# S5 outputs on one core: kernel tables stationary, chunks moving, and features brought to the partitions through DRAM

## The chip, the cores and the metric

One core of a Trainium2 chip runs the whole program in one launch. The metric is device time in microseconds. The profile comes from one further execution of the same program. Engines are named as in the profile: PE multiplies (PEld loads its stationary operand), DVE is the vector engine, ACT the scalar engine, POOL the general one, and SP issues most DMAs. A number such as L1950 is a line of the kernel.

## The reference, cut to what matters

Two layers with a mixture of experts behind each run over 512 prompt tokens and 64 sample tokens. The change lies in layer 1, an S5 layer: 64 channel groups of 16 channels, each with 64 complex states, and a GLU behind them.

```python
def _s5_scan(u, s0_re, s0_im, a_re, a_im, b_re, b_im, c_re, c_im, d, log_dt):
    ...
    A_bar = jnp.exp(dt * A)
    B_bar = ((A_bar - 1.0) / A)[..., None] * (b_re.astype(F32) + 1j * b_im.astype(F32))
    ...
    def step(s, ub):
        bu = jnp.einsum('gpc,blgc->blgp', B_bar, ub.astype(jnp.complex64))
        states = _linear_scan(jnp.broadcast_to(A_bar, bu.shape), bu, s)
        y = jnp.einsum('gcp,blgp->blgc', Cm, states).real
        return states[:, -1], y
    ...
    y = jnp.moveaxis(y, 0, 1).reshape(Bn, T, S5_WIDTH) + d.astype(F32) * uf

def _s5_mixer(x, ...):
    u = x @ w_in
    y, s_re, s_im = _s5_scan(u, ...)
    z = jax.nn.gelu(y).astype(x.dtype) @ w_out
    val, gate = jnp.split(z, 2, axis=-1)
    return val * jax.nn.sigmoid(gate), s_re, s_im
```

## The kernel before

All arithmetic is fp32. Large products split each operand into a rounded part hi (ACT) and a rest lo (DVE) and add three matmuls (`mm3`, L2554 to L2556).

The S5 layer works on chunks of CL = 8 tokens: NC_P = 64 chunks of the prompt, NC_S = 8 of the sample, NCH = 72 together. Two channel groups make a pair (PAIRS = 32), one in partitions 0 to 63, the other in 64 to 127. The steps are these.

1. `u_product`: u = x @ w_in, copied to `ub`, written to DRAM (`u_d`) and read back as `ut`, where the partitions are (token in the chunk, channel of the group) and the free dimensions are group and chunk.
2. `x_products`: what each chunk adds to the state, copied by ACT (`x_in`) into `zst`, whose slot s holds the state ahead of chunk s. Slots 0 to 64 are the prompt's, S_AT = 68 is the sample's initial state, and 69 to 76 follow.
3. PE multiplies the tables of C and powers of the pole (`ox`, built by DVE) with B into the kernel matrix `ksb`; 32 DMAs place it shifted in `mm_`, 16 for each half of the groups (semaphores s5_m0, s5_m1).
4. DVE scans: `join` in two levels, 16 sequential steps over every fourth slot (`Z_STEPS`), then `between(c)` for a quarter of the pairs each, which fills the slots in between and increments `z_done`.
5. `pad_states(c)`: ACT copies a quarter of `zst` into `spad`, zero outside the group's half of the partitions, with chunks contiguous.
6. `outputs(i)`, 8 rounds of 8 groups. The chunks are stationary (72 columns of `ut` or `spad`), the tables move (128 columns of `mm_` or `ox`):

```python
out = ps[0:NCH, 2 * (i % 2) + j // 4, P * (j % 4):P * (j % 4) + P]
te.matmul(out, ut[:, g_, :], mm_[:, g_, :], start=True, stop=False)
for ri in range(2):
    ins = te.matmul(out, spad[(i // 2) % 2][:, ri, pair % QP, b, :], ox[:, ri, 1:CL + 1, pair, :],
                    start=False, stop=(ri == 1))
```

   The result has chunks in partitions. ACT applies gelu into `ych`, PE transposes it (`outputs_t`), ACT and DVE split it into `yt_hi` and `yt_lo` (`y_hi`; the loop over `yth_s5`). In the queues a round's transposes stand behind the next round's products.
7. `token_major`: z = y @ w_out for five tiles of 120 tokens (the last 96), in two phases of two 512-column halves, all of `yt` against w_out pieces 2 to 5. A half of a tile is 24 matmuls. ACT's sigmoid and DVE's two operations (the GLU, added to `xtok`) free the PSUM banks for the next tile but one.

Each w_out piece is a 2 MB DMA (`load(c)`), split by `hi(c)` and `lo(c)`. `raw_of` says where it lands: before, piece 2 on `zst`'s place, the others in raw[0] and raw[1], which `ut` and `mm_` still occupy until the last output product; so `load(3)` waits for `y_mm` 8. Four of the five tiles of x lie in DRAM (`x_d`) while their place in SBUF holds tables.

All queues are written out by hand: each engine runs its own list in order and waits on semaphores.

Of the kernel before, what the change touches and what calls it, by code (L numbers as in the profile page):

```python
# [4 lines left out]
F32 = mybir.dt.float32  # L5
# [54 lines left out]
def stream_kernel(nc, a, o):  # L60

    with ExitStack() as ctx:
# [503 lines left out]
        def experts_sp(sp_, l, table=None):  # L566
# [481 lines left out]
        SPAD_N = 4 * 2 * QP * 2 * NCH  # L1048
        HOLE_AT = UT_AT + G * NCH * 4
        SPAD_AT = [Z_AT + SLOTS_Z * 2 * PAIRS * 4, HOLE_AT]  # L1050
        W_AT = SPAD_AT[0] + SPAD_N
        END_AT = W_AT + PAIRS * 2 * P * 4
        PF_AT = RAW_AT[1] + 4 * CHUNK - 2048
        ub_at = YT_AT + 8192
        Y2_AT = ub_at + G * NCH * 4
        zst = at("s5_z", [P, SLOTS_Z, 2, PAIRS], Z_AT)
        ut = at("s5_ut", [P, G, NCH], UT_AT)
        spad = [at(f"s5_spad{i}", [P, 2, QP, 2, NCH], SPAD_AT[i]) for i in range(2)]
        QT = PAIRS // 4
        SPILLED = 4  # L1060
# [3 lines left out]
        assert HOLE_AT + 12288 <= PF_AT and SPAD_AT[1] + SPAD_N <= PF_AT and Y2_AT + 8192 + 512 <= XTOK_AT  # L1064
# [3 lines left out]
        ub = at("s5_u", [P, KT, CL, NCH], ub_at)  # L1068
# [3 lines left out]
        ox = at("s5_o", [P, 2, CL + 1, PAIRS, GC], FT_AT)  # L1072
# [57 lines left out]
        pf = at("s5_pf", [P, 2, CL, PAIRS], PF_AT)  # L1130
# [14 lines left out]
        ych = [at(f"s5_y{i}", [P, CL, P], x_at) for i, x_at in enumerate((w_tmp0_at, w_tmp0_at + 4 * CL * P))]  # L1145
# [5 lines left out]
        raw_slot = [1, 0, 0, 1, 0, 1]  # L1151
        raw_z = at("raw_z", [P, CHUNK], Z_AT)
        raw_of = [raw[1], raw[0], raw_z, raw[1], raw[0], raw[1]]
        assert 4 * CHUNK <= SPAD_AT[0] - Z_AT
        u_d = nc.dram_tensor("u_d", (KT, P, CL, NCH), F32, kind="Internal").ap()
# [18 lines left out]
        PAR_A = PAR_TAB + 16 * 5  # L1174
        PAR_OUT = PAR_A + 16 * SPILLED
        PAR_BACK = PAR_OUT + 16 * SPILLED
# [22 lines left out]
        def s5_sp(sp_):  # L1199
# [37 lines left out]
            table(pf[:].rearrange("p r s a -> p (r s a)"), "pf", "pf")  # L1237
# [6 lines left out]
            sp_.wait_ge(s("x_split"), 2 * NT)  # L1244
            c_rows(0, "re")
            c_rows(1, "im")
            for m in range(KT):
                u_store(m)
                if m == 5:
                    u_load(0)  # L1250
# [3 lines left out]
            sp_.wait_ge(s("s5_fill"), 16)  # L1254
            sp_.wait_ge(s("o_c"), 2 * O_TURNS)
            sp_.wait_ge(s("s5a"), 8)
            for i in range(SPILLED):
                sp_.dma_start(xtok[0:TILES[i][1], i, :], x_d[P * i:P * i + TILES[i][1]]).then_inc(s("s5_par"), 16)

            sp_.wait_ge(s("m_zero"), 2)  # L1260
# [7 lines left out]
            sp_.wait_ge(s("stf"), 1)  # L1268
# [3 lines left out]
            sp_.wait_ge(s("spad"), PAIRS // QP)  # L1272
            load(2)
            sp_.wait_ge(s("y_mm"), 8)
            load(3)
            sp_.wait_ge(s("w_landed0"), count[0] + 32)
# [7 lines left out]
        def o_turn(t):  # L1284
# [6 lines left out]
            return ox[:, r_, 1:CL + 1, pairs], (c_of(ct), p_of(0)), (c_of(ctn), p_of(1))  # L1291
# [10 lines left out]

        def o_done_no(t):
            return 2 * t + 3 if t < O_TURNS - 1 else 2 * O_TURNS

        def s5_pool(pool):
            g = nc.gpsimd
            pool.wait_ge(s("w_m"), W_ALL)
# [20 lines left out]
            pool.wait_ge(s("o_c"), 2 * O_TURNS)  # L1329
            for i in range(2):  # L1330
                g.memset(spad[i][:], 0.0).then_inc(s("s5_pool"), 1)
            ln_gains_after(pool)

        def ln_gains_after(pool):
            pool.wait_ge(s("yt_s5"), 8)
            ln_gains_pool(pool, "mix1")
# [31 lines left out]
        def s5_act(act):  # L1368
# [14 lines left out]
            def u_out(i):  # L1383
# [4 lines left out]
                sa.activation(ub[:, m, :, n2 * half:n2 * half + n2],  # L1388
                              ps[:, i % 4, 0:HALF].rearrange("p (n s) -> p s n", s=CL), ACT.Copy).then_inc(s("ub"), 1)
# [22 lines left out]
            sa.activation(ox[:, :, 0], ct[:], ACT.Copy).then_inc(s("s5a"), 1)  # L1412
# [10 lines left out]
            def x_in(quarter):  # L1423
                for i in range(4 * quarter, 4 * quarter + 4):
                    act.wait_ge(s("x_done"), i + 1)
                    for ri in range(2):
                        for sl, n0, n1 in ((1, 0, NC_P), (S_AT - NC_P + 1, NC_P, NCH)):
                            ins = sa.activation(zst[:, n0 + sl:n1 + sl, ri, 2 * i:2 * i + 2],
                                                ps[:, 5 + i % 2, 0:4 * NCH].rearrange("p (r a n) -> p r n a", r=2, a=2)[:, ri, n0:n1],
                                                ACT.Copy)  # L1430
# [20 lines left out]
            act.wait_ge(s("s5_pool"), 6)  # L1451
            act.wait_ge(s("s5_pt"), 3)
            sa.activation(stf[0:PAIRS].rearrange("p a b -> p (a b)"), ps[0:PAIRS, 0, :], ACT.Copy).then_inc(s("stf"), 1)

            def pad_states(c):
                act.wait_ge(s("z_done"), Z_STEPS + c + 1)
                if c >= 2:
                    act.wait_ge(s("y_mm"), 2 * (c - 1))
                for b in range(2):
                    r_ = slice(64 * b, 64 * b + 64)  # L1460
                    for n0, n1, sl in ((0, NC_P, 0), (NC_P, NCH, S_AT - NC_P)):
                        ins = sa.activation(spad[c % 2][r_, :, :, b, n0:n1],
                                            zst[r_, n0 + sl:n1 + sl, :, QP * c:QP * c + QP].rearrange("p n r a -> p r a n"),
                                            ACT.Copy)
# [1274 lines left out]
```

## Time and profile before

| what | value |
|---|---|
| three runs | 1405.02, 1407.22, 1411.2 us; median 1407.22 |
| the profiled execution, its own time | 1409.71 us |
| its span, first to last instruction | 1408.2 us |
| granted clock of PE, mean over the span | 0.927 of full speed |
| busy in the span: PE, DVE, ACT, POOL | 88%, 70%, 50%, 9% |
| share of PE in the chain that ended last | 75%; DVE 14%, DMA 4%, ACT 2% |

The profile shows one execution, so sums over its rows are compared with that execution's own 1409.71 us. Times of events count from the span's start. "x8" is a count of instructions. An fp32 matmul appears as two instructions, one for each pass. "Idle before" is how long the engine stood still before a row, with what released it.

### The profile page before, as it was taken

The page shows a single profiled execution, that of the slowest core. Times are in us where ns is not written, and L with a number is a line of the kernel's source. Part 1 is how long each engine was busy: PE and PEld are TensorE (multiplying, and loading weights), DVE is VectorE, ACT ScalarE, POOL GpSimd, SP SyncE. Part 2 cuts the span into 40 slices and gives each one's busy share as a digit, 9 for nine tenths or more (in the row PEclk, how much of TensorE's full clock was granted, in tenths as well). Part 3 has the DMA queues.
Part 4 walks back from the last instruction along what each step waited for, and adds up shares of the span by engine and source line. Part 5 has one row for each costly group of instructions (what it writes and reads, how often), then busy time and mean ns, then how long its engine had stood idle before and what let it go on. Part 6 is the DMA issues. An engine that isn't in the chain of part 4 may idle for free.

```text
span 1408.2 us, 17515 instructions
## 1 busy us (share of the span) xinstructions
PE 1236.4 (88%) x6913; PEld 966.1 (69%) x6913; DVE 991.6 (70%) x1057; ACT 706.8 (50%) x637; POOL 127.1 (9%) x190
## 2 busy tenths in 40 slices
PE   5899999699889999999369737899978999999975
PEld 5898889477467777777259627777845777777752
DVE  5895564776848888888598895423465688887857
ACT  4562322311448777777321716512353877777750
POOL 2001000000310000000400110000004000000012
PEclk9999999599899999999769968999989999999997
DMA  9622110161689999998733690531048799999937
GB/s 259 234 69 66 56 66 7 21 219 66 236 310 366 406 378 399 390 383 311 234 90 127 91 114 3 210 121 60 1 180 317 285 400 401 396 389 393 379 105 198
DMA packets 90063, 307.57 MB, mean 218 GB/s; under 512 B 32120, under 2 KB 50164, under 8 KB 77588
## 3 DMA queue, kind: packets, MB, share of 16 engines
q1 hardware_dynamic: 74260, 252.59, 50.7%
q0 software_dynamic: 15744, 54.18, 12.2%
q8 instruction: 39, 0.64, 0.2%
q14 instruction: 20, 0.16, 0.0%
HBM read 267.49 MB, written 36.90 MB: 216 GB/s over the span
## 4 chain that ended last, share of the span: by engine, by line
PE 75%; DVE 14%; DMA 4%; issue 2%; ACT 2%; POOL 1%; SPq 0%; DVEq 0%; ACTq 0%; POOLq 0%
PE ps L2554 20%; PE ps L2556 20%; PE ps L2555 20%; PE ps L823 2%; PE ps L1950 2%; PE ps L848 2%; DMA raw<-in_w_in_ab 1%; DMA ygat<-yg,slot 1%; PE ps L2667 1%; PE ps L1948 1%; DVE hf L2446 1%; PE ps L867 1%; PE ps L2665 1%; PE ps L2634 1%; DVE s_jtmp L1739 1%
## 5 line engine op out<-in xcount | busy, mean ns | idle before, releaser
L755 DVE TENSOR_TENSOR wlo<-raw,whi 128x4096 fp32r<-128x4096 f32 x92 | 405.6, 4423 | 119.2 <-ACT whi L658 118.6
L658 ACT ACTIVATE whi<-raw 128x4096 fp32r<-128x4096 f32 x92 | 333.3, 3627 | 48.1 <-PE ps L2556 20.4
L2554 PE MATMUL ps<-whi,xet_lo 128*96 128x512 f32 x528 | 212.9, 403 | 8.5 <-issue 8.3
L2556 PE MATMUL ps<-whi,xet_hi 128*96 128x512 f32 x528 | 209.3, 396 | 0.0
L2555 PE MATMUL ps<-wlo,xet_hi 128*96 128x512 f32 x528 | 209.0, 396 | 0.0
L2554 PE MATMUL ps<-ft_hi,wlo 128*128 128x288 f32 x512 | 158.7, 310 | 4.9 <-DVE wlo L2296 3.5
L2555 PE MATMUL ps<-ft_lo,whi 128*128 128x288 f32 x512 | 155.3, 303 | 0.0
L2556 PE MATMUL ps<-ft_hi,whi 128*128 128x288 f32 x512 | 154.9, 303 | 0.0
L2554 PEld LDWEIGHTS ps<-whi,xet_lo 128*96 128x96 f32 x528 | 87.2, 165 | 47.8 <-issue 13.7
L2556 PEld LDWEIGHTS ps<-whi,xet_hi 128*96 128x96 f32 x528 | 85.9, 163 | 37.2
L2555 PEld LDWEIGHTS ps<-wlo,xet_hi 128*96 128x96 f32 x528 | 86.1, 163 | 35.2 <-issue 1.1
L2554 PE MATMUL ps<-whi,yt_lo 128*120 128x512 f32 (+1 forms) x240 | 97.0, 404 | 13.8 <-DVE yt_lo L2491 7.8
L2554 PEld LDWEIGHTS ps<-ft_hi,wlo 128*128 128x128 f32 x512 | 100.9, 197 | 7.0 <-issue 4.3
L2555 PEld LDWEIGHTS ps<-ft_lo,whi 128*128 128x128 f32 x512 | 100.8, 197 | 0.3
L2556 PEld LDWEIGHTS ps<-ft_hi,whi 128*128 128x128 f32 x512 | 100.4, 196 | 0.0
L2554 PE MATMUL ps<-whi,ht_lo 128*96 128x512 f32 x240 | 96.4, 402 | 0.0
L2555 PE MATMUL ps<-wlo,yt_hi 128*120 128x512 f32 (+1 forms) x240 | 95.5, 398 | 0.0
L2556 PE MATMUL ps<-whi,yt_hi 128*120 128x512 f32 (+1 forms) x240 | 95.4, 397 | 0.0
L2556 PE MATMUL ps<-whi,ht_hi 128*96 128x512 f32 x240 | 94.8, 395 | 0.0
L2555 PE MATMUL ps<-wlo,ht_hi 128*96 128x512 f32 x240 | 94.6, 394 | 0.0
L2554 PEld LDWEIGHTS ps<-whi,yt_lo 128*120 128x120 f32 (+1 forms) x240 | 43.4, 181 | 27.5 <-DVE yt_lo L2491 8.6
L1804 DVE TENSOR_TENSOR sg<-sg,ps 120x512 f32<-120x512 f32 (+1 forms) x10 | 6.9, 686 | 69.4 <-ACT sg L1505 69.4
(456 smaller groups left out, 1959.4 us busy)
## 6 DMA issues: line engine op xcount, KB each, us to landing
raw<-in_moe_w_gate SPq DMA_DIRECT2D x32, 2048.0 KB, 9.4
raw<-in_moe_w_up SPq DMA_DIRECT2D x32, 2048.0 KB, 9.6
raw<-in_moe_w_down SPq DMA_DIRECT2D x32, 2048.0 KB, 11.3
yg<-ysb POOLq DMA_DIRECT2D x32, 384.0 KB, 8.9
xe<-xg POOLq DMA_DIRECT2D x28, 384.0 KB, 7.7
raw<-in_w_in_ab SPq DMA_DIRECT2D x16, 512.0 KB, 6.8
xg<-zeros POOLq DMA_DIRECT2D x4, 1536.0 KB, 13.6
raw<-in_w_out_s SPq DMA_DIRECT2D x3, 2048.0 KB, 11.0
```

Of the source, the lines that this page charges most:

```text
L658: sa.activation(whi[q][:], raw[home][:], ACT.Copy).then_inc(s(f"hi{q}" + L), 1)
L755: v.tensor_tensor(wlo[q][:], raw[home][:], whi[q][:].bitcast(F32), ALU.subtract).then_inc(s(f"lo{q}" + L), 1)
L823: ins = te.matmul(ps[0:CAP, 2 + half, :], onehot[e][0:n, i, :], xtok[0:n, i, 512 * half:512 * half + 512], start=(i == 0), stop=(i == NT - 1))
L848: ins = te.transpose(ps[:, 4 + k // 4, P * (k % 4):P * (k % 4) + CAP], xe[0:CAP, k:D:KT], ident[0:CAP, 0:CAP])
L867: ins = te.transpose(ps[:, 6, P * k:P * k + CAP], hx[0:CAP, k:F_EXP:4], ident[0:CAP, 0:CAP])
L1739: ins = tt(jtmp[:, k, 0:n], src, poles[lv][:, k, :, pairs].rearrange("p (x r) a -> p x r a", x=1).to_broadcast([P, n, 2, QP]), M)
L1948: te.matmul(out, ut[:, g_, :], mm_[:, g_, :], start=True, stop=False)
L1950: ins = te.matmul(out, spad[(i // 2) % 2][:, ri, pair % QP, b, :], ox[:, ri, 1:CL + 1, pair, :], start=False, stop=(ri == 1))
L2446: link(v.reciprocal(f_[:], hp[:]))
L2554: te.matmul(out, l_lo, r_hi, start=first, stop=False)
L2555: te.matmul(out, l_hi, r_lo, start=False, stop=False)
L2556: return te.matmul(out, l_hi, r_hi, start=False, stop=last)
```

## The change

The 8 rounds of outputs turn their operands round: the tables `mm_` and `ox` are stationary, 128 columns, and the chunks move, NCZ = 76 columns (72 chunks and the 4 slots between prompt and sample). `zst` itself moves, so the padded copies go. `chunk_products` (with the kernel matrix) of rounds 0 to 2 stand ahead of PE's wait for the scan's end; `state_products` follow each quarter's `between`. The result has (token in the chunk, channel) in partitions, so gelu's output goes to DRAM (`y_d`) in eight stores per pair of rounds and comes back with features in partitions as `yraw`, from which `y_hi` and `y_lo` split it. The DMAs of the kernel matrix are first in SP's queue after `ut`; the five spilled tiles of x come back after `lo(2)`; piece 2 of w_out lands on xtok's place, pieces 3 to 5 in raw[0], raw[1], raw[0]; the table `pf` moves to the fifth tile's place. PE does the first halves of tiles 0 and 1 before their second halves. The gate weights of layer 1's first expert wait for `lo(5)`.

```diff
-                sp_.wait_ge(s("lo_done"), (9 + q, 20 + 2 * q)[l])
+                sp_.wait_ge(s("lo_done"), (9 + q, 22)[l])
...
+        NCZ = S_AT + NC_S
+        chunk_cols = ((0, NC_P, 0), (NC_P, NCH, S_AT - NC_P))
...
-        ox = at("s5_o", [P, 2, CL + 1, PAIRS, GC], FT_AT)
+        ox = at("s5_o", [P, 2, PAIRS, CL + 1, GC], FT_AT)
...
-        raw_of = [raw[1], raw[0], raw_z, raw[1], raw[0], raw[1]]
+        raw_x = at("raw_x", [P, CHUNK], XTOK_AT)
+        raw_of = [raw[1], raw[0], raw_x, raw[0], raw[1], raw[0]]
...
+            def y_store(b):
+                sp_.wait_ge(s("y_gelu"), 2 * b + 2)
+                rows = y_d[2 * b:2 * b + 2].rearrange("m (g c) s n -> s c (m g) n", c=GC)
+                for st in range(CL):
+                    sp_.dma_start(rows[st], ych[b % 3][GC * st:GC * st + GC].rearrange("p m g n -> p (m g) n")
+                                  ).then_inc(s(f"y_out{b % 2}"), 16)
+
+            def y_load(b):
+                sp_.wait_ge(s(f"y_out{b % 2}"), 16 * CL * (b // 2 + 1))
+                if b:
+                    sp_.wait_ge(s("yt_raw"), 16 * b)
+                sp_.dma_start(yraw[b][:].rearrange("p m s n -> p m (s n)"),
+                              y_d[2 * b:2 * b + 2].rearrange("m p s n -> p m (s n)")).then_inc(s("yt_raw"), 16)
+
+            y_store(0)
+            for b in range(1, 4):
+                y_store(b)
+                y_load(b - 1)
+            y_load(3)
             sp_.wait_ge(s("y_mm"), 8)
             load(3)
-            sp_.wait_ge(s("w_landed0"), count[0] + 32)
+            sp_.wait_ge(s("lo_done"), s5_split(2, 1))
+            for i in range(SPILLED):
+                sp_.dma_start(xtok[0:TILES[i][1], i, :], x_d[P * i:P * i + TILES[i][1]]).then_inc(s("s5_par"), 16)
+            sp_.wait_ge(s("ytl_s5"), 8)
             load(4)
             load(5)
...
-            pad_states(0)
-            pad_states(1)
-            for i in range(8):
+            for i in range(6):
                 y_gelu(i)
-                if i in (1, 3):
-                    pad_states(2 + i // 2)
-                if i:
-                    y_hi(i - 1)
-            y_hi(7)
+            y_hi(0)
+            y_hi(1)
+            y_gelu(6)
+            y_gelu(7)
+            y_hi(2)
+            y_hi(3)
             hi(2)
+            for i in range(4, 8):
+                y_hi(i)
             hi(3)
             hi(4)
...
+            between(3)
...
+            for i in range(4):
+                y_lo(i)
             lo(2)
+            for i in range(4, 8):
+                y_lo(i)
             lo(3)
             lo(4)
...
+            def chunk_products(i):
+                if i % 4 == 0:
+                    pe.wait_ge(s(f"s5_m{i // 4}"), 16 * 16)
+                if i >= 4:
+                    pe.wait_ge(s("y_gelu"), i - 3)
+                for j in range(8):
+                    te.matmul(y_out_of(i, j), mm_[:, 8 * i + j, :], ut[:, 8 * i + j, :], start=(j < 2), stop=False)
+
+            def state_products(i):
+                pe.wait_ge(s("z_done"), Z_STEPS + i // 2 + 1)
+                for j in range(4):
+                    pair = 4 * i + j
+                    for ri in range(2):
+                        for b in range(2):
+                            r_ = slice(64 * b, 64 * b + 64)
+                            ins = te.matmul(y_out_of(i, 2 * j + b), ox[r_, ri, pair, 1:CL + 1, :].rearrange("p s c -> p (s c)"), zst[r_, 0:NCZ, ri, pair],
+                                            start=False, stop=(j == 3 and ri == 1))
+                ins.then_inc(s("y_mm"), 1)
...
+                    if j == 0:
+                        token_major(0, 0, (1, 2), 2, halves_=(0,))
+                        token_major(1, 1, (1, 2), 2, halves_=(0,))
```

On PE, at the end of the scan, the queue before has the transposes of the final states, and then one group's kernel-matrix product and its two state products in turn:

```order
L1931 MATMUL ps<-ident,s_z 32x128 [waits z_done]
L1931 MATMUL ps<-ident,s_z 32x128 x3
L1948 MATMUL ps<-s_m,s_ut 72x128 [waits x_in,s5_m0,s5_drain,spad,stf,o_c]
L1950 MATMUL ps<-s_o,s_spad_181 72x128 x2
L1948 MATMUL ps<-s_m,s_ut 72x128
```

At the same place it now has:

```order
L1962 MATMUL ps<-s_ut,s_m 128x76 [waits x_in,s5_m0,s5_drain,o_c]
L1962 MATMUL ps<-s_ut,s_m 128x76 x23
L1982 MATMUL ps<-ident,s_z 32x128 [waits z_done]
L1982 MATMUL ps<-ident,s_z 32x128 x3
L1971 MATMUL ps<-s_z,s_o 128x76 [waits z_done]
L1971 MATMUL ps<-s_z,s_o 128x76 x15
```

Twenty-four kernel-matrix products moved ahead of the wait for the scan, and no wait for padded copies is left.

On SP, from the last DMA of the kernel matrix to the gate weights, the queue before has:

```order
L1265 DMA s_m<-s_k 16x16x16 x2
L1270 DMA out_p_s_re<-s_stf 32x128 [waits stf]
...
L1204 DMA raw_z<-in_w_out_s 128x8x512 [waits lo_done,spad]
L1204 DMA raw_50<-in_w_out_s 128x8x512 [waits lo_done,y_mm]
L1204 DMA raw_49<-in_w_out_s 128x8x512 [waits lo_done,w_landed0]
L1204 DMA raw_50<-in_w_out_s 128x8x512 [waits lo_done]
```

Now it has (raw_49 is raw[0], raw_50 is raw[1]):

```order
L1207 DMA raw_x<-in_w_out_s 128x8x512 [waits s5a,lo_done,o_c,s5_fill]
L1273 DMA out_p_s_re<-s_stf 32x128 [waits s5a]
...
L1279 DMA y_d<-s_y_249 16x16x72 [waits y_gelu]
L1279 DMA y_d<-s_y_249 16x16x72 x7
L1286 DMA s_yraw_183<-y_d 128x2x576 [waits yt_raw,y_out0]
L1286 DMA s_yraw_184<-y_d 128x2x576 [waits yt_raw,y_out1]
L1207 DMA raw_49<-in_w_out_s 128x8x512 [waits lo_done,y_mm]
L1298 DMA xtok<-x_d 120x1024 [waits lo_done]
L1298 DMA xtok<-x_d 120x1024 x3
L1298 DMA xtok<-x_d 96x1024
L1207 DMA raw_50<-in_w_out_s 128x8x512 [waits lo_done,ytl_s5]
```

Piece 2 of w_out moved ahead of everything, and piece 3 now stands behind 32 stores and 4 loads of y.

## Rows read from the trace of the kernel before

**Rows 1.** Windows: busy us and count per engine, PEclk, DMA share, GB/s.

```profile
842.00:852.00 10.00, 1.04 (x4) 0.43 (x4) 9.55 (x18) 5.03 (x5) 0.00 (x0) 0.50 0.03 7
...
914.00:1028.00 114.00, 113.78 (x540) 89.12 (x539) 40.38 (x48) 29.32 (x30) 0.00 (x0) 1.00 0.16 59
```

**Rows 2.** The chain that ended last: start us, us, what.

```profile
847.55 2.25 ACT s_spad L1462 x2
...
897.96 0.44 PE ps L1950 x4
898.61 0.45 PE ps L1950 x4
899.08 10.98 DMA raw<-in_w_out_s
910.08 1.92 ACT whi L1346
912.03 2.30 DVE wlo L1517
914.37 0.49 PE ps L2554
...
916.26 0.24 PE ps L2555
...
964.13 0.23 PE ps L2556
```

**Rows 3.** Timeline of PE at the first half of tile 0: start, length, idle before.

```profile
906.72 0.75 PE L2554 MATMUL ps<-whi,yt_lo 128*120 128x512 f32 x1 [5.78 <-DVE wlo L1517]
```

**Rows 4.** Timeline of DVE: end of the third between; the last y_lo.

```profile
856.91 0.79 DVE L1743 TENSOR_TENSOR s_z<-s_z,s_jtmp 128x608 f32<-128x608 f32 x1
...
901.31 2.44 DVE L1787 TENSOR_TENSOR yt_lo<-ps,yt_hi 128x288 fp32r<-128x288 f32 x4 [4.49 <-ACT yt_hi L1481]
```

**Rows 5.** Groups of PE, 760 to 915: count, busy us, mean ns, idle before.

```profile
L1950 PE MATMUL ps<-s_o,s_spad 128*72 128x128 f32 x256 | 39.5, 278 | 0.0
```

**Rows 6.** Timeline of PE in layer 0: products over 64 of 128 rows.

```profile
218.11 1.16 PE L2642 MATMUL ps<-vtok,ktok 64*128 64x128 f32 x16
225.75 0.43 PE L2667 MATMUL ps<-sc,vtok 64*128 64x64 f32 x2
226.11 0.43 PE L2665 MATMUL ps<-ha_q,srn 128*128 128x64 f32 x2
```

**Rows 7.** Groups of ACT, 760 to 1015.

```profile
L1462 ACT ACTIVATE s_spad<-s_z 64x1024 f32<-64x1024 f32 x8 | 15.9, 1990 | 4.7 <-DVE s_z L1743 4.7
...
L1481 ACT ACTIVATE yt_hi<-ps 128x288 fp32r<-128x288 f32 x16 | 9.6, 721 | 0.0
L1473 ACT ACTIVATE s_y<-ps 72x512 f32<-72x512 f32 x16 | 8.7, 593 | 16.3 <-PE ps L1950 16.3
...
L1412 ACT ACTIVATE s_o<-s_ct 128x1024 f32<-128x1024 f32 x1 | 1.0, 1047 | 0.0
```

**Rows 8.** Groups of weight loads: every eighth element (experts), contiguous (S5).

```profile
L848 PEld LDWEIGHTS ps<-ident,xe 96*128 96x128 f32 x24 | 3.1, 202 | 0.3
...
L1829 PEld LDWEIGHTS ps<-ident,xtok 120*128 120x128 f32 x8 | 0.9, 141 | 0.0
```

**Rows 9.** Timeline of SP's DMA issues.

```profile
739.05 3.67 SPq L1242 DMA_DIRECT2D x_d<-xtok  x4
...
772.20 5.62 SPq L1230 DMA_DIRECT2D s_ut<-u_d  x8
...
814.48 23.29 SPq L1265 DMA_DIRECT2D s_m<-s_k  x32
```

**Rows 10.** DMA issues, 700 to 960: count, KB each, median us to landing.

```profile
raw<-in_w_out_s SPq DMA_DIRECT2D x3, 2048.0 KB, 11.0
u_d<-s_u SPq DMA_DIRECT2D x8, 288.0 KB, 2.4
...
s_ut<-u_d SPq DMA_DIRECT2D x16, 72.0 KB, 5.0
```

More of the change, by code:

```diff
@@ L1252, in s5_sp @@
             u_load(2)
[L1254 to L1260, printed above, removed]
+            sp_.wait_ge(s("m_zero"), 3)
             for half in range(2):
@@ L1411, in s5_act @@
             act.wait_ge(s("s5a"), 6)
[L1412 removed]
+            sa.activation(ox[:, :, :, 0, :], ct[:], ACT.Copy).then_inc(s("s5a"), 1)
             def w_out_of_psum(quarter):
@@ L1449, in s5_act @@
                               ACT.Copy).then_inc(s("s5_drain"), 1)
-            act.wait_ge(s("s5_pool"), 6)
             act.wait_ge(s("s5_pt"), 3)
[L1453 to L1464, printed above, removed]
-                ins.then_inc(s("spad"), 1)
+            sa.activation(stf[0:PAIRS].rearrange("p a b -> p (a b)"), ps[0:PAIRS, 0, :], ACT.Copy).then_inc(s("s5a"), 1)
@@ L1467, in y_gelu @@
             def y_gelu(i):
                 act.wait_ge(s("y_mm"), i + 1)
[L1470 to L1475 removed]
+                if i == 6:
+                    act.wait_ge(s("y_out0"), 16 * CL)
@@ L1476, in y_gelu @@
+                for n0, n1, gap in chunk_cols:
+                    ins = sa.activation(ych[(i // 2) % 3][:, i % 2, :, n0:n1].rearrange("p (g b) n -> p b g n", b=2),
+                                        y_banks(i)[:, :, :, n0 + gap:n1 + gap], ACT.Gelu_apprx_tanh)
                 ins.then_inc(s("y_gelu"), 1)
             def y_hi(i):
-                act.wait_ge(s("yt_s5"), i + 1)
-                for hb_ in range(2):
-                    ins = sa.activation(yt_hi[:, i, :].rearrange("p (n t) -> p t n", t=CL)[:, 4 * hb_:4 * hb_ + 4, :],
-                                        ps[:, 4 + 2 * (i % 2) + hb_, 0:4 * NCH].rearrange("p (t n) -> p t n", n=NCH), ACT.Copy)
@@ L1849, in u_product, with token_major @@
                 ins.then_inc(s("y"), 1)
-            def token_major(i, j, slots, first_chunk, route=False):
+            def token_major(i, j, slots, first_chunk, route=False, halves_=(0, 1)):
                 t0, n = TILES[i]
-                for half in range(2):
+                for half in halves_:
                     if half and route:
@@ L1925, in s5_pe, with y_out_of @@
                         ins = te.matmul(ps[0:2 * GC, 3 + i % 2, P * j:P * j + P], bd[:, ri, pair, :],
-                                        ox[:, ri, 0:CL, pair, :], start=(ri == 0), stop=(ri == 1))
+                                        ox[:, ri, pair, 0:CL, :].rearrange("p s c -> p (s c)"), start=(ri == 0), stop=(ri == 1))
                 ins.then_inc(s("s5_fill"), 1)
+            def y_out_of(i, j):
+                return ps[:, y_bank(i) + j % 2, NCZ * (j // 2):NCZ * (j // 2) + NCZ]
+            def chunk_products(i):
[15 more added lines that the diff above has]
+                ins.then_inc(s("y_mm"), 1)
+            pe.wait_ge(s("o_c"), 2 * O_TURNS)
+            pe.wait_ge(s("s5_drain"), 16 + 8)
+            pe.wait_ge(s("x_in"), 16)
+            for i in range(3):
+                chunk_products(i)
             pe.wait_ge(s("z_done"), Z_STEPS)
```

153 lines of the change are left out of this document (68 added, 85 removed).

## The prediction

> **What bounds the kernel now.** I read the windows first, to find out which part of the S5 layer still waits on TensorE. From 914 to 1028 it does nothing else: 113.78 us of matmuls in 114 us, clock 1.00; from 842 to 852 it worked 1.04 us of 10, at 0.50 of the clock, which is 1.2 GHz [rows 1]. So whatever the change does has to act ahead of 914, and PE then carries any shift unchanged to the end of the layer; the router and the experts behind it start from PE's last product.
>
> The chain of waits says what stands ahead of 914 [rows 2]. ACT's padded copies begin at 847.55; PE's output matmuls follow and end at 899.06; only then is the buffer of `ut` free for the next piece of `w_out`, whose DMA takes 10.98 us; hi (1.92) and lo (2.30) of its first half come next, and at 914.37 PE starts on it. PE had begun the first half of tile 0 at 906.72, after 5.78 us idle [rows 3], so that half took 7.4 us (cold at first); a warm one is 24 matmuls at 0.23 to 0.24 us [rows 2], 5.6 us. The point to compare is "two half tiles done": before, 914.37 + 5.6 = 920.0.
>
> DVE sets the beginning: the third `between` ends at 857.70 [rows 4], the first released the copies at 847.55, so each costs 5.08 us and the scan ended at 842.47.
>
> **The change part by part.** All clock times below are on the trace of before.
>
> *Products.* The old `outputs` had 8 rounds of 24 fp32 matmuls, two passes each (256 passes stand for the 128 state matmuls) [rows 5]; six passes of 128 columns repeat every 0.65 us, 0.109 each [rows 2]. The new rounds have 16 passes over 128 rows and 32 over 64 rows, all with 76 columns moving. A full pass is then 76/128 of 0.109, 0.065 us: 1.04 us for the 16. For the half-height ones the nearest row is the layer-0 product of the same kind, 64 rows, halves alternating: 16 passes of 128 columns in 1.16 us, 0.07 each [rows 6], so the halves overlap. Bounds for 76 columns: 0.042 (that row scaled) and 0.065 (no overlap at all). I take 0.06, near the upper one, since 128 stationary columns are still loaded for each: 1.9 us. Going from half-height to full-height passes also costs: the alternating pairs in layer 0 start 0.36 us apart [rows 6] where two 64-column passes would need 0.11, so 0.25 per switch, two a round, 0.5 us. A round is 3.45 us, between 2.4 and 3.6.
>
> The unknown is that the moving operand is now `zst` itself, every 64th element (256 bytes apart). No matmul of before moves such a tile. Two rows bound it. ACT's copy of those very slices takes 1990 ns against 1047 ns for a contiguous one of the same length [rows 7]: almost twice. TensorE's own strided read, of weights at every 8th element, takes 202 ns against 141 ns [rows 8]: some 0.5 ns more per column, and an fp32 pass, at 0.85 ns a column, leaves room for that. I take the engine's own row: no extra cost. The Trainium skill speaks against it: "Advanced Engine Details and Errata", SBUF Cachelines, says that accesses that touch a new 16-byte line each time are penalised; both rows agree in kind, and by the rule at ACT's size the sum would be that of the second rival.
>
> *When.* `chunk_products` 0 to 2 need the first 16 DMAs of the kernel matrix. SP issued all 32 in 23.29 us from 814.48 [rows 9], 0.73 each; the first half is out at 826 and lands 5 us later [rows 10]. Three rounds at 1.2 GHz are 6.3 us, 831 to 837.5: hidden by the scan. Uncovered they would cost 3 us. The first two state rounds start at 847.6, cold: 3.8 + 2.1 us, to 853.5. With 3.45 a round after that and chunk 3 still to do, the pairs 2 and 3 end near 859, 4 and 5 near 866, and 6 and 7 (DVE's fourth `between` ends at 862.8, earlier) near 873. The padded copies, 2 x 1.99 us for each quarter, are gone from ACT [rows 7]; the new gelu, 512 and 64 elements, is some 0.85 us by the old one's 593 ns.
>
> *The way through DRAM.* It replaces the PE transposes. Per pair of rounds SP issues 8 stores of 16x16 rows of 288 bytes, then one load of 576 KB. The mirror image is in the trace: eight `ut` loads took SP 5.62 us [rows 9], and 72 KB ones of exactly these rows land after 5.0 us [rows 10]. I use 5.7 and 5.0. The load has 2304-byte rows; 288 KB of them, in the other direction, took 2.4 us [rows 10], so 2.4 to 4.8, taken as 4.5. Going through SP's program in order:
> stores 0: 854.4 to 860.1, landed 865; stores 1: to 865.8; load 0: 866, landed 871. Stores 2: 866.8 to 872.5; load 1: landed 877. ACT's queue holds the two `y_hi` of load 0 ahead of gelu 6 and 7; y_hi with its strided writes is 1.2 us (two of 721 ns that overlapped [rows 7]), so these gelus end at 875. Stores 3: 875 to 881, landed 886; load 2: landed 886; load 3, which waits for stores 3: 886.3 to 890.8. y_hi twice, 2.4, and the last y_lo (two took 2.44 in four pieces [rows 4]), 1.2: **all of y is there at 894**.
>
> *After it.* PE does the first half of tiles 0 and 1: 7.4 + 5.6 = 13.0 us, to 907. The second `w_out` piece is issued behind load 3, at 887; with 11.0 us to land [rows 10] and 1.92 + 2.30 [rows 2] its first half is ready at 902: hidden by those 13 us, with 5 to spare. The fourth piece's lo stands on DVE ahead of tile 0's GLU, and PE's third tile waits for that at 918; by the same prices, behind the five `xtok` rows that return, lo is done between 912 and 918. I count 0, at worst 2.
>
> *Edits at nothing.* The fifth spilled tile and the later `pf` table delay SP around 739 to 743 [rows 9] by some 1 us; DVE reads pf only after PE's last u product, and SP has waits for `ub` in between that take the delay up. The gap columns lengthen `ut` by 4 in 72. The extra pieces of `u_out` lie on ACT while PE multiplies. POOL's memsets leave a queue nobody waits for. The gate weights of layer 1 load later, but are read only after PE's last product.
>
> Sum: 920.0 - 907.0 = **13.0 us less**. The profiled execution took 1409.71 (span 1408.2 and 1.5 around it), which gives 1396.7; the median of the three runs, 1407.22, is 2.5 below it: **1394.2**.
>
> **The rivals.**
> *Slower: the stores.* One store batch is 2048 rows of 288 bytes, 128 for each of 16 engines; at the pace of the `s_m` rows (16 an engine in 0.73 us [rows 9]) an engine needs at most 46 ns a row. Nothing in the trace writes rows that short to DRAM. With batch time B the last of y comes at 854.4 + 4B + 11 (receipt 3, load 4.5, split 3.6) once the stores and not ACT or SP set the pace; the gain is gone at B = 10.4 (81 ns a row) and a 0.5% loss, 7 us, is reached at 12.1 (95 ns). At three times 46 ns B is 17.7: y at 936, 29 us more, 1436. For it: SBUF-to-SBUF and DRAM-to-SBUF rows tell nothing of DRAM writes. Against: 2304-byte rows went out to DRAM in 2.4 us [rows 10]. The Trainium skill, "DMA: Bandwidth & Descriptors", Specifications, says that under 512 bytes an engine reads, modifies and writes; no run here shows it yet.
>
> *No change: strided moving reads at ACT's rate.* A half-height pass takes 0.123 (0.065 by 1990 over 1047), a round 5.5 us; eight of them from 847.6, with 2 more while cold and 3 hidden, end near 890, y is there at 910, the two halves at 923: 3 us more, 1410. Were the halves to overlap fully, it would be half of that and nothing lost.
>
> *Less than forecast: the second piece of w_out, or the returning x, is late.* They share the queue with loads 2 and 3. If lo is ready at 912 instead of 902, 5 us of the 13 go: 1399.
>
> **How the numbers follow.** A difference of 0.5%, 7 us, is what a measurement here can tell. Forecast (7 to 21 us less; 21 if SP's 32 stores run without a pause, y at 886): 0.70. Late w_out (2 to 8 less): 0.08. Strided reads (6 less to 6 more): 0.12. Slow stores: 0.10. Faster 0.70 and a third of the late case, 0.73; same 0.17; slower 0.10. The range runs from 1386, SP without a pause, to 1407, which holds the late case and half of the strided one.
>
> **What would show it.** Right: chunk products of 0 to 2 under the scan; pace of the state passes near 0.06 us; last state product near 873; last y_lo near 894; no PE pause after that; PE's last product of the layer 13 us earlier. The prediction falls if stores land more than 8 us after issue, if state passes take 0.12, or if PE waits for lo in its first four half tiles.

## The result and the profile after

The changed kernel takes 1421.34 us (median of 9 runs, 1416.54 to 1426.15) against 1410.84 us of the kernel before in the same measurement: ratio 1.0075, 95% interval 1.0061 to 1.009. It is slower by three quarters of a per cent where 1394.2 was forecast. A ratio leaves out runs that took over 1.5% longer than the fastest run of the same kernel. The profiled execution took 1419.67 us, its span is 1418.1.

Up to the end of the scan the two traces agree: the first transposes of the scan's last states (L1982) start at 842.78, those of before (L1931) at 842.48. In the other kernels' traces they start between 840.27 and 845.62, so times of two kernels are compared from there on. The windows of the changed kernel, columns as in [rows 1], show where they part:

```profile
842.00:852.00 10.00, 5.17 (x42) 4.57 (x44) 9.55 (x18) 2.26 (x3) 0.00 (x0) 0.50 0.58 211
847.00:895.00 48.00, 46.79 (x336) 45.21 (x336) 17.84 (x27) 7.53 (x17) 0.00 (x0) 0.50 0.31 66
895.00:914.00 19.00, 0.00 (x0) 0.00 (x0) 11.40 (x8) 10.62 (x10) 2.65 (x4) 0.50 0.86 248
...
939.00:1037.00 98.00, 97.85 (x474) 76.87 (x474) 32.20 (x44) 23.82 (x27) 0.00 (x0) 1.00 0.11 43
```

PE multiplies without a gap from 847.9 to 894.7, and its clock stays at 0.50 (1.2 GHz) all that time; the weight loads (second number) are as busy as the products. Then it stands still for 19 us and is busy for the rest of the layer, as before. The timeline of PE gives the pace (x48 is three rounds of kernel-matrix products, x64 two rounds of state products):

```profile
830.12 10.49 PE L1962 MATMUL ps<-s_ut,s_m 128*128 128x76 f32 x48 [8.35 <-DMA s_m<-s_k]
842.78 1.04 PE L1982 MATMUL ps<-ident,s_z 128*32 128x128 f32 x4 [2.16 <-DVE s_z L1790]
847.87 7.11 PE L1971 MATMUL ps<-s_z,s_o 64*128 64x76 f32 x64 [4.05 <-DVE s_z L1764]
...
865.58 3.69 PE L1962 MATMUL ps<-s_ut,s_m 128*128 128x76 f32 x16
869.20 3.70 PE L1971 MATMUL ps<-s_z,s_o 64*128 64x76 f32 x32
872.83 3.69 PE L1962 MATMUL ps<-s_ut,s_m 128*128 128x76 f32 x16
...
890.96 3.70 PE L1971 MATMUL ps<-s_z,s_o 64*128 64x76 f32 x32
914.03 0.78 PE L2583 MATMUL ps<-whi,yt_lo 128*120 128x512 f32 x1 [19.37 <-DVE yt_lo L1807]
```

From start to start a chunk round takes 3.62 us (865.58 to 869.20), 0.226 for each of 16 passes, and a state round 3.63 (869.20 to 872.83), 0.113 for each of 32. A round is 7.25 us where 3.45 was priced, and the last state product ends at 894.66 (890.96 and 3.70) instead of 873. The first half of tile 0 starts at 914.03; its row before is 906.72 [rows 3].

The chain that ended last takes over there:

```profile
894.71 0.72 ACT s_y L1495 x2
...
899.37 3.85 DMA s_yraw<-y_d
...
903.28 7.11 DMA s_yraw<-y_d
...
910.41 1.24 ACT yt_hi L1501
...
911.68 2.31 DVE yt_lo L1807 x2
914.00 17.31 DMA raw<-in_w_out_s
...
931.33 1.93 ACT whi L1375
...
933.28 3.74 DVE wlo L1537 x2
...
938.41 0.70 DVE xtok L1829
```

So the last gelu, eight stores, two loads, hi and lo follow the last product, 19.4 us in all; in the chain of before piece 3 of `w_out` stands in this place [rows 2]. (Pieces are numbered as in the program, 2 to 5; the prediction's "second piece" is piece 3, its "fourth piece" piece 4.) SP's queue shows the stores unhindered and what lies beside the last load:

```profile
895.44 3.83 SPq L1279 DMA_DIRECT2D y_d<-s_y  x8
899.37 4.29 SPq L1286 DMA_DIRECT2D s_yraw<-y_d  x2
903.75 0.42 SPq L1207 DMA_DIRECT2D raw<-in_w_out_s  x1
904.22 5.52 SPq L1298 DMA_DIRECT2D xtok<-x_d  x5
```

The row of 17.31 us at 914.00 is piece 4, with piece 5 behind it in the queue. PE's third tile waits for the GLU behind lo of piece 4, but for 0.8 us only. PE's last `w_out` product of the layer ends at 1036.2; before, it was 1028.0. Of the 9.9 us between the two spans 8.2 are lost there; the other 1.7 come later, where the traces of these kernels differ by as much among themselves.

### The profile page after: what moved, and what is told of

It is laid out like the page before. It is cut to its first block, busy times and chain, and to the rows that moved or that the text cites. A ratio compares the mean times of both kernels' runs of the same rounds, so it can differ in the third digit from the quotient of the medians.

```text
span 1418.1 us, 17386 instructions
## 1 busy us (share of the span) xinstructions
PE 1245.0 (88%) x6849; PEld 973.0 (69%) x6849; DVE 990.5 (70%) x1049; ACT 685.1 (48%) x621; POOL 122.2 (9%) x189
## 4 chain that ended last, share of the span: by engine, by line
PE 73%; DVE 16%; DMA 5%; issue 3%; ACT 2%; SPq 1%; POOL 1%; DVEq 0%; ACTq 0%; POOLq 0%
PE ps L2583 20%; PE ps L2585 19%; PE ps L2584 19%; PE ps L823 2%; PE ps L1971 2%; PE ps L848 2%; PE ps L1962 1%; DMA raw<-in_w_out_s 1%; DMA raw<-in_w_in_ab 1%; DVE hf L2475 1%; PE ps L2696 1%; PE ps L867 1%; PE ps L2694 1%; DMA ygat<-yg,slot 1%; PE ps L2663 1%
## 5 line engine op out<-in xcount | busy, mean ns | idle before, releaser
L2583 PE MATMUL ps<-whi,yt_lo 128*120 128x512 f32 (+1 forms) x240 | 97.2, 405 | 27.9 <-DVE yt_lo L1807 19.4
L348 POOL DMA_INDIRECT xg<-xtok,slot x20 | 31.7, 1585 | 255.6 <-issue 255.6
```

Of the source, the lines that this page charges most:

```text
L348: pool.indirect_dma_start(out=xg, out_offset=bass.IndirectOffsetOnAxis(ap=slot[0:n, k, i:i + 1], axis=0), in_=xtok[0:n, i, :], in_offset=N ...
L2583: te.matmul(out, l_lo, r_hi, start=first, stop=False)
```

## The experiments

Two theories stood at the outset. **A:** a pass pays for its 128 stationary columns and then for its 76 moving ones, at a clock that such products keep at 0.50. **B:** something that the clock doesn't change sets the pace, such as the strided reading of `zst`. Later came **D**, on stalls in the transfers behind the products. Each kernel starts from the changed one; its ratio is to the kernel before, run beside it.

### Raising the clock first

Both kernels put wide products on a free bank, ahead of the scan's end and of the first state product; the second kernel has one more ahead of each of rounds 3 to 7.

```diff
+            def warm(bank, times):
+                for _ in range(times):
+                    te.matmul(ps[:, bank, 0:6 * NCZ], ident[:], ut[:, 0:6, :].rearrange("p g n -> p (g n)"), start=True, stop=True)
...
+            warm(1, 3)
             pe.wait_ge(s("z_done"), Z_STEPS)
...
             ins.then_inc(s("s5_pt"), 1)
+            warm(1, 2)
             state_products(0)
```

> Five wide matmuls (128 rows, 128 stationary and 456 moving columns, output to an unused bank) stand on PE ahead of the scan's end and ahead of the first state products; nothing else changes. Theory A (the narrow products run at the granted clock of 0.50, and a full one pays its 76 columns and the load of its 128 stationary columns one behind the other): the clock is 1.00 when the state products begin. If it then stays there, a chunk pass takes 0.113 us instead of 0.226, a state pass 0.057 instead of 0.113, a round 3.63 instead of 7.25; the last state product ends near 873 instead of 894.7, y is there near 895, and the execution takes about 1398 to 1402. Should the narrow products lose the clock again after a few us, only the first one or two rounds gain and the time is 1412 to 1420. Theory B (the time of a pass is set by something that the clock doesn't change, such as reading zst at a stride or the drain between halves): passes stay at 0.226 and 0.113 at the clock of 1.00 as well, and the time is 1421 to 1424, the wide matmuls' own cost.

> As the kernel with five wide matmuls, and one more wide matmul (two passes, 0.8 us at full clock, 1.5 at half) ahead of each of rounds 3 to 7. Theory A: if the narrow products keep the clock by themselves, 4 us slower than that kernel; if they lose it, this one holds it up between rounds and is the faster of the two, 1402 to 1408. Theory B: 1425 to 1432, since the five wide ones only add to PE's queue.

The first measured 1419.51 us, ratio 1.0074 (1.0047 to 1.0101). Its windows show that the narrow products, which begin at 848.0, lose the clock again some 3 us later:

```profile
844.00:850.00 6.00, 4.97 (x41) 3.26 (x41) 5.72 (x11) 1.87 (x2) 0.00 (x0) 1.00 0.78 292
850.00:856.00 6.00, 6.00 (x51) 5.86 (x48) 5.79 (x10) 1.42 (x4) 0.00 (x0) 0.56 0.11 18
```

The second took 1405.24 to 1432.61 us in ten runs, median 1424.53, ratio 1.0056 (1.0018 to 1.0094). One wide product a round did not hold the clock up reliably: the mean granted clock of the span is 0.928 in the shortest run and 0.911 in one of 1425.95 us. In the profiled run the clock came back only for the last two rounds, and these rows tell most:

```profile
886.00:892.00 6.00, 6.00 (x67) 5.38 (x68) 0.00 (x0) 0.71 (x2) 0.00 (x0) 1.00 0.61 147
```

```profile
885.96 2.37 PE L1977 MATMUL ps<-s_z,s_o 64*128 64x76 f32 x32
888.25 1.03 PE L1958 MATMUL ps<-s_ut,ident 128*128 128x456 f32 x2
889.12 1.90 PE L1968 MATMUL ps<-s_ut,s_m 128*128 128x76 f32 x16
890.96 2.36 PE L1977 MATMUL ps<-s_z,s_o 64*128 64x76 f32 x32
```

At the clock of 1.00 a chunk pass is 0.115 us (889.12 to 890.96, by 16) and a state pass 0.072 (885.96 to 888.25, by 32): the clock halves the first and takes a third off the second. B falls as the whole story, but a full-clock round of 4.13 us is still more than the 3.45 priced.

### What a pass consists of

Four kernels each change one size of the products: 76 contiguous elements in place of the strided ones, 38 moving columns, 128 moving columns for the kernel matrix, and 64 stationary columns. All but the third leave out a part of the outputs. Below is the line that each changes, in this order. `flat` takes 128 columns of `ut` from the group's first one on, and that kernel's results lie 128 columns apart in PSUM. The second kernel cuts the moving side of the state products likewise; the fourth also does each kernel-matrix product as two of 64 stationary columns (the diff of the next section).

```diff
-                            ins = te.matmul(y_out_of(i, 2 * j + b), ox[r_, ri, pair, 1:CL + 1, :].rearrange("p s c -> p (s c)"), zst[r_, 0:NCZ, ri, pair],
+                            ins = te.matmul(y_out_of(i, 2 * j + b), ox[r_, ri, pair, 1:CL + 1, :].rearrange("p s c -> p (s c)"), ut[r_, 2 * pair + ri, :],
...
-                    te.matmul(y_out_of(i, j), mm_[:, 8 * i + j, :], ut[:, 8 * i + j, :], start=(j < 2), stop=False)
+                    te.matmul(y_out_of(i, j), mm_[:, 8 * i + j, :], ut[:, 8 * i + j, 0:NCZ // 2], start=(j < 2), stop=False)
...
+                    te.matmul(y_out_of(i, j, P if 8 * i + j < G - 1 else NCZ), mm_[:, 8 * i + j, :], flat(8 * i + j), start=(j < 2), stop=False)
...
+                            ins = te.matmul(y_out_of(i, 2 * j + b)[0:64], ox[r_, ri, pair, 1:CL // 2 + 1, :].rearrange("p s c -> p (s c)"), zst[r_, 0:NCZ, ri, pair],
```

> State products move 76 contiguous elements of ut instead of every 64th element of zst (so the states' share of the outputs is not computed; the number and shape of the products stay). If strided reading costs time: a state pass falls from 0.113 to 0.042 to 0.065 us, a round from 7.25 to about 5.5. Theory A: no change, 0.113, and the last state product within 1 us of 894.7.

One run, 1420.81 us. The timeline of PE has the changed kernel's pace, 7.04 us for two state rounds (859.41 to the next row at 866.45), 3.63 for a chunk round:

```profile
855.78 3.69 PE L1962 MATMUL ps<-s_ut,s_m 128*128 128x76 f32 x16
859.41 7.11 PE L1971 MATMUL ps<-s_ut,s_o 64*128 64x76 f32 x64
```

So at the clock of 0.50 the stride of 256 bytes costs nothing in these products of 64 rows and 128 stationary columns.

> All products of the change move 38 columns instead of 76 (half of the chunks get no outputs); 128 stationary columns as in the changed kernel, whose clock there is 0.50. Theory A, load and move one behind the other: a chunk pass takes 0.226 - 0.063 = 0.163 us. If the load alone sets the pace: 0.226, unchanged. If moving alone sets it: 0.113. State passes: 0.113 in the second case, 0.08 in the first.

One run, 1420.26 us. Its timeline refutes A's sum of load and move:

```profile
874.18 3.63 PE L1962 MATMUL ps<-s_ut,s_m 128*128 128x38 f32 x16
877.75 3.64 PE L1971 MATMUL ps<-s_z,s_o 64*128 64x38 f32 x32
881.32 3.63 PE L1962 MATMUL ps<-s_ut,s_m 128*128 128x38 f32 x16
```

With half of the moving columns a chunk pass takes 0.223 us (3.57 by 16), not 0.163. The moving columns don't set the pace; that the 128 stationary ones do follows with the split kernels below. The Trainium skill, "TensorE: Matmul & The Clock Gate", LDWEIGHTS, says that a load's time in ns is its columns divided by 1.2, which for 128 gives an estimate of 107; the pass of 0.115 at the clock of 1.00 is near that, the 0.223 at 0.50 is twice as much, so the formula fits the full clock alone.

> The kernel-matrix products move 128 columns instead of 76 (the 52 extra are the next group's first chunks, whose results nobody reads; the last group keeps 76); everything else, the 128 stationary columns included, as in the changed kernel. Theory A: a chunk pass is load plus move, 0.226 + 0.087 = 0.313 us at the clock of 0.50, or 0.115 + 0.043 = 0.158 at 1.00; with the greater share of moving columns the clock may rise in these rounds. If load and move ran side by side, 128 columns would cost 0.214 at 0.50 as in the cold first rounds of the kernel before.

One run, 1406.86 us, with 52 more columns in each kernel-matrix product. The timeline, and below it the windows:

```profile
857.31 3.78 PE L1965 MATMUL ps<-s_ut,s_m 128*128 128x128 f32 x16
861.02 5.06 PE L1974 MATMUL ps<-s_z,s_o 64*128 64x76 f32 x64
866.01 2.05 PE L1965 MATMUL ps<-s_ut,s_m 128*128 128x128 f32 x16
867.99 2.36 PE L1974 MATMUL ps<-s_z,s_o 64*128 64x76 f32 x32
```

```profile
850.00:861.00 11.00, 10.73 (x80) 10.39 (x80) 10.55 (x19) 1.43 (x4) 0.00 (x0) 0.50 0.19 40
862.00:883.00 21.00, 21.00 (x250) 19.82 (x248) 5.79 (x7) 5.77 (x12) 0.00 (x0) 0.99 0.54 106
```

At 0.50 a pass of 128 columns takes 0.232 us, next to 0.226 for 76 and 0.223 for 38; and with the wider products the clock rises and stays. The added columns cost next to nothing, and the kernel with them is faster than the changed one. Chunk rounds then take 1.98 us, 0.124 a pass.

> State products have 64 stationary columns instead of 128 (the states' share of the outputs for tokens 4 to 7 of each chunk is left out), the kernel-matrix products are done as two matmuls of 64 stationary columns each. Moving columns, strides and the order are unchanged. Theory A (load and move one behind the other at 0.50): a state pass falls from 0.113 to about 0.087 us if only half of the load goes, at the clock of 0.50. If the load alone sets the pace, it falls to 0.057. Theory B (strided reading, or switching between the halves): a state pass stays at 0.113.

One run, 1401.3 us. With 64 stationary columns the clock rises to 1.00 by itself; chunk rounds take 1.20 us, state rounds 2.23:

```profile
856.00:862.00 6.00, 6.00 (x108) 5.49 (x106) 5.76 (x10) 1.54 (x5) 0.00 (x0) 1.00 0.56 96
```

```profile
858.34 1.27 PE L1963 MATMUL ps<-s_ut,s_m 128*64 128x76 f32 x32
859.54 2.29 PE L1973 MATMUL ps<-s_z,s_o 64*64 64x76 f32 x32
861.77 1.27 PE L1963 MATMUL ps<-s_ut,s_m 128*64 128x76 f32 x32
```

Its last state product ended at 872.1 and the first half of tile 0 began at 893.43: the 873 and 894 of the prediction, from a kernel whose round is 3.43 us, the 3.45 of the prediction. The round agrees by chance: its parts are 1.20 and 2.23 with no time for switches, where 1.04, 1.9 and 0.5 were priced, and half of the state's outputs are missing.

So this run shows what the rest of the prediction is worth when the products end on time. It is 7.9 us faster than the kernel before beside it (1409.15), and the fourth tile's router product (L386) starts 8.7 us earlier than before (1019.17 for 1027.86), where 13.0 were forecast. PE's third tile loses the difference:

```profile
920.68 0.50 PE L2585 MATMUL ps<-whi,yt_lo 128*120 128x512 f32 x1 [2.78 <-DVE xtok L1829]
```

PE waits 2.78 us for the GLU behind lo of piece 4, and then its clock falls (0.60 from 921 to 925). In this chain the transfer of piece 4 takes 19.43 us, where the prediction used 11.0, and two GLU operations of 0.7 us each follow lo.

### All products in two halves

```diff
+                    for h in range(2):
+                        te.matmul(y_out_of(i, j)[64 * h:64 * h + 64], mm_[:, 8 * i + j, 64 * h:64 * h + 64], ut[:, 8 * i + j, :],
+                                  start=(j < 2), stop=False)
...
+                            for h in range(2):
+                                ins = te.matmul(y_out_of(i, 2 * j + b)[64 * h:64 * h + 64],
+                                                ox[r_, ri, pair, 4 * h + 1:4 * h + 5, :].rearrange("p s c -> p (s c)"),
+                                                zst[r_, 0:NCZ, ri, pair], start=False, stop=(j == 3 and ri == 1))
```

> The same products as in the changed kernel, all of them computed, but each one as two matmuls of 64 stationary columns, whose outputs are partitions 0 to 63 and 64 to 127 of the same bank. Moving columns, banks, order and the way through DRAM are unchanged. Theory A (128 stationary columns are loaded ahead of 76 moving ones, which doubles a pass, and the clock stays at 0.50 on such products): the clock rises to 1.00 within some 6 us of the first state product, as in the kernel with half of the state columns; a chunk round takes 1.27 us. The state round is 2.3 us if the two column halves run side by side, 4.6 if they follow each other. Last state product near 872 in the first case, y there near 892, the two half tiles done near 906 and the execution near 1401; near 888 and 1414 in the second. Theory C (it was the smaller number of outputs, not the split, that helped there): clock at 0.50, last product later than 894, 1420 or more.

1404.21 us, ratio 0.9955 (0.9935 to 0.9974): the change gains once its products are split. Timeline of PE, start to start 1.20 and 2.88 us:

```profile
866.87 1.27 PE L1963 MATMUL ps<-s_ut,s_m 128*64 128x76 f32 x32
868.08 2.95 PE L1974 MATMUL ps<-s_z,s_o 64*64 64x76 f32 x64
870.96 1.27 PE L1963 MATMUL ps<-s_ut,s_m 128*64 128x76 f32 x32
```

Counted from the start of the transposes (L1986 here, L1982 in the changed kernel) the last state product ends after 34.1 us (845.14 to 879.19) instead of 51.9 (842.78 to 894.66): 17.8 us, and the two ratios differ by 1.2%, 17 us. A round takes 4.08 us here and 4.13 in whole products at the clock of 1.00 (the second kernel with wide products): the chunk part is shorter, the state part longer. What the split won is the clock. In the list of PE's waits one has grown, from 0.8 us to 3.9, the GLU behind lo of piece 4:

```profile
PE ps L2587 <- DVE xtok L1829: 3.9, 1, 3.9
```

The Trainium skill, "TensorEngine Tiling (Array Packing)", When to Use Tiling, proposes column tiling where the stationary side has 64 columns or fewer; here it also pays to cut 128 in two (a chunk round of 1.20 us against 1.84 at the clock of 1.00).

> Only the kernel-matrix products are split into two matmuls of 64 stationary columns; state products keep 128. Theory A, with the split products alone enough to raise the clock: chunk rounds 1.27 us, state rounds 2.3 at the clock of 1.00, as with all split. If the state products with 128 columns lose the clock each time: chunk rounds between 1.3 and 1.9, state rounds 3.6, last product near 880, 1408.

One run, 1404.71 us. The clock rose only between 862 and 868, and stayed, with state products of 128 columns; these take 2.29 us a round, less than the 2.88 of the split ones. Splitting the chunk products alone is enough for the clock, but later: the last product ends 36 us after the start of the transposes (843.21 to 879.45).

```profile
855.35 2.29 PE L1963 MATMUL ps<-s_ut,s_m 128*64 128x76 f32 x32
857.57 7.11 PE L1973 MATMUL ps<-s_z,s_o 64*128 64x76 f32 x64
...
866.60 2.36 PE L1973 MATMUL ps<-s_z,s_o 64*128 64x76 f32 x32
868.89 1.27 PE L1963 MATMUL ps<-s_ut,s_m 128*64 128x76 f32 x32
```

Two readings follow. At the clock of 0.50 a chunk round of split products takes 2.22 us (855.35 to 857.57) where whole ones take 3.62, with the same moving columns: there the 128 stationary columns set the pace. At 1.00 a state round takes 2.29 us with 128 stationary columns and 2.23 with 64 (the kernel with half of the columns): there the load does not set the pace of the state products.

> All products split, and the state products move 76 contiguous elements of ut instead of every 64th element of zst (the states' share of the outputs is not computed). At the clock of 0.50 the stride made no difference. If it costs time at 1.00, the state round falls from the split kernel's (2.3 us by the kernel with half of the columns) to about 1.3, since a pair of state passes there took 0.143 us where two lone chunk passes of the same columns take 0.075. If the round stays at 2.3, row halves that write the same columns follow each other, and reading zst is free at either clock.

One run, 1399.52 us. At the clock of 1.00 the stride does cost: a split state round takes 1.22 us on contiguous elements and 2.88 on `zst`. Whole state products on contiguous elements were not run at this clock; that the stride holds their 2.29 us too is likely, and not shown.

```profile
865.99 1.28 PE L1974 MATMUL ps<-s_ut,s_o 64*64 64x76 f32 x64
867.21 1.27 PE L1963 MATMUL ps<-s_ut,s_m 128*64 128x76 f32 x32
```

### The order behind the products

```diff
             hi(3)
-            hi(4)
...
+                    if j == 1:
+                        hi(4)
...
             lo(3)
-            lo(4)
...
+                    if j == 1:
+                        lo(4)
...
+            sp_.wait_ge(s("ytl_s5"), 8)
             sp_.wait_ge(s("lo_done"), s5_split(2, 1))
             for i in range(SPILLED):
                 sp_.dma_start(xtok[0:TILES[i][1], i, :], x_d[P * i:P * i + TILES[i][1]]).then_inc(s("s5_par"), 16)
-            sp_.wait_ge(s("ytl_s5"), 8)
```

> All products split, and two orders changed behind them: hi and lo of the fourth piece of w_out stand behind tile 1's sigmoid and GLU instead of ahead of tile 0's, and the five rows of xtok come back after the last y_lo instead of ahead of it. Theory D (the way through DRAM has two stalls left: the last y load lies beside the third piece and xtok, 8.8 us instead of 4.5, and PE waits some 3 us for the GLU behind lo of the fourth piece and starts cold again): y is there 2 to 4 us earlier than in the split kernel, PE has no pause from the first half tile on, and the execution takes 5 to 8 us less than the split kernel's, about 1394. Rival: the stalls are covered by other waits (lo of the third piece, x's return), and the time is that of the split kernel within 2 us.

1399.76 us, ratio 0.9916 (0.989 to 0.9942), the lowest ratio found; its interval overlaps slightly with the split kernel's. Half of D holds. PE's wait for the GLU is gone, and with it a restart at the clock of 0.50; but y is not there earlier: 21.4 us pass between the last product and the first half tile, as in the split kernel, because the last y load still takes 8.78 us, with piece 3 of `w_out` beside it. From the chain:

```profile
883.36 8.78 DMA s_yraw<-y_d
```

> As the split kernel with the two orders changed, and the third piece of w_out is issued only when the last y load has landed. Theory D: that load took 8.8 us with the third piece issued 0.5 us behind it and takes 4.3 to 4.8 alone, so y is there 4 us earlier; lo of the third piece (issue 888, 11 us to land, 4.2 for hi and lo of the first half) is ready near 903.5, just ahead of PE's first two half tiles, which end near 904.5. The execution takes 3 to 4 us less than the 1399.8 of that kernel, 1396. Rival: the third piece comes too late and PE waits for lo: the time is 1399 to 1403.

1401.24 us, ratio 0.9934 (0.9919 to 0.9948). In the chain the load is shorter, 6.29 us, and 18.8 us pass instead of 21.4:

```profile
886.97 6.29 DMA s_yraw<-y_d
```

So piece 3 beside the load explains 2.5 us of the 8.8; the 4.3 to 4.8 that D expected of a lone load was too low. The rival is not seen: PE doesn't wait for lo. Yet the time isn't better than that of the kernel without this wait; the intervals overlap, and the two ran in different measurements. In the two profiled executions the gain does arrive: from the end of the last state product to the fourth tile's router product 140.2 us pass (878.14 to 1018.33) instead of 143.0 (874.34 to 1017.38). But the transposes at the scan's end start at 844.06 in this one and at 840.27 in the other, though the programs are the same up to there, and a spread of that size hides 2.6 us.

> The changed kernel with its 128 stationary columns and slow products, and only the two orders behind it changed (fourth piece's hi and lo behind tile 1's GLU, xtok back after the last y_lo). Theory A: the products are what made the kernel slower, so the last state product stays near 894.7 and the two orders win only what the stalls cost, 1 to 5 us: 1416 to 1420, still slower than before. Theory D in its strong form (the transfers and not the products are the cause): 1405 to 1412.

1416.68 us, ratio 1.0053 (1.0033 to 1.0073): without the split the two orders win some 3 us by the ratios (their intervals overlap), and the kernel stays slower than before. With the split kernel's 17 us beside it: the products, not the transfers, made the loss.

## Why the prediction was wrong

**The step that failed** is the pace of the products, 3.45 us a round. It went wrong in its price and in its clock.

The price: "A full pass is then 76/128 of 0.109, 0.065 us", and for the half-height ones "I take 0.06, near the upper one, since 128 stationary columns are still loaded for each". The row that was scaled has 72 stationary columns under 128 moving ones [rows 5]. A load of 72 would take some 0.065 us, an estimate from the 0.115 that 128 take, so that row's 0.109 is the pace of its moving columns. With the operands turned round the load of 128 columns is the longer part; at the clock of 0.50 a pass takes nearly the same for 38, 76 and 128 moving columns (0.223, 0.226, 0.232). The prediction named the load for the half-height passes alone, and left it out of the full ones. At full clock a chunk pass is 0.115 us for 0.065. A state pass is 0.072 for 0.06, and that is not the load's doing, since 64 stationary columns leave it at 0.070. With switches at nothing the round is 4.13 us.

**The larger part of the loss is the clock.** The price was taken from rows at 1.00, and a rise after the first state round was assumed ("cold: 3.8 + 2.1 us"). The narrow products never brought it: PE was busy 46.79 of 48 us at 0.50, where a round takes 7.25. So of 3.8 us too many in a round 0.7 are the price at full clock and 3.1 the clock. The split kernel, whose round of 4.08 us is hardly shorter than a whole one at 1.00, has the clock and is faster than the kernel before. That the shape of the products decides about the clock is shown by the kernels with 128 moving and with 64 stationary columns; why it does is not.

What depended on them moved with them: the last state product 21.7 us late (894.66 for 873), y 20 us late (914.0 for 894), and 8.2 us lost at the end of the layer where 13.0 were forecast to be won, 21.2 apart.

**A second term was too small, and the late products hid it.** For PE's wait for the GLU behind lo of piece 4 the prediction has "I count 0, at worst 2". The changed kernel waits 0.8 us, but y came 20 us late there. In the kernel whose y came on time PE waits 2.78 us and restarts at a lower clock, and 8.7 of the 13.0 us arrive; in the split kernel the wait is 3.9. Piece 4 needs 17 to 20 us to land with piece 5 behind it, not 11.0, and the GLU's own two operations, 1.4 us, were left out.

**What held.** Kernel-matrix products 0 to 2 lie under the scan, with 2.16 us to spare, though they took 10.49 us for 6.3. From the last product to y 19.4 us pass, for 21 forecast, but by errors that cancel: eight stores are issued in 3.83 us (5.7 forecast) and land in 2.3 at the median (5.0), while the last load, which waits for the one ahead of it, took 7.11 beside `w_out` (4.5); hi and lo take 3.55 (3.6). Small stores, the rival on the other side, are no bottleneck; their slowest landing is 7.1 us. The receipt of 3 us in that rival's sum stood on no row. Piece 3 of `w_out` was ready ahead of need. The switch between half-height and full-height passes, priced at 0.25, is not to be seen: rounds of 16 and of 32 passes take the same 3.62 and 3.63 us, start to start.

**The strided rival** named a time nearer to the result than the forecast (1410), and a pass of 0.123 near the measured 0.113, by luck: its mechanism is wrong for the clock at which the kernel ran, since the contiguous operand took as long. The argument in the prediction, that a pass leaves room for the slower reading, holds at 0.50. At 1.00 it fails, as the split kernels show (2.88 against 1.22 us a round); there the rule of the Trainium skill in "Advanced Engine Details and Errata", SBUF Cachelines, which was set aside, agrees with the trace, while at 0.50 no penalty shows.

Whether a split kernel that keeps `zst` contiguous for PE would bring that 1.7 us per round to the total was not tried, since it also changes what DVE's scan reads.

## What to carry to other kernels

Price a matmul by the longer of two times, the load of its stationary columns and the passage of its moving ones, and before you turn operands round, look up which of the two set the row that you scale. A busy PE is not a PE at full clock: read the granted clock of the stretch, and ask whether the new products would keep it; here two products of 64 stationary columns, side by side, brought it and one of 128 with 76 moving columns didn't. A term that seems to hold in a kernel that runs late is not confirmed: look at it again in a kernel that is on time, as with the wait for the GLU.

## What was not expected of the hardware

- With 128 stationary fp32 columns a full-height pass takes 0.223 to 0.232 us at the clock of 0.50 for 38, 76 and 128 moving columns alike; at 1.00 it is 0.115 for 76 and 0.124 for 128. At 0.50 two half-height passes together take as long as one full one (0.113 each).
- With 76 moving columns the clock stayed at 0.50 for 48 us of uninterrupted products; with 128 in the kernel-matrix products alone it was 0.99 from 862 on.
- Reading a moving operand of 76 elements every 256 bytes is free at 0.50 and takes more than twice the time at 1.00 (2.88 against 1.22 us a round): the first in products of 64 rows and 128 stationary columns, the second in products of 64 by 64.
